# Taking the unread products and transposes out of TensorE's program, in a two-layer streaming encoder step

## The chip, the cores and the metric

One core of one Trainium2 chip runs the whole program. The metric is the device time in microseconds (us) of one execution. Several runs of a kernel are summed up by their median. One more execution is taken by the hardware profiler, and all rows below are from that one.

## The reference, cut to what matters

Two groups of tokens go through the same weights: 256 frames of a new stream and 8 running streams of 16 frames, 384 tokens in all, with a model width of 1024. There are two layers. Each layer first mixes along time, then along channels. The channel mixer of layer 0 is dense; that of layer 1 sends each token to two of eight experts.

```
def mixer_layer(x, ...):
    h = rms_norm(x, norm_g)
    u = h @ w_in                                            # (tokens, 1536)
    a = u[:, :512] * sigmoid(u[:, 512:1024])
    c = silu(layer_norm(depthwise_conv31(a) + conv_b))
    z = (pool_means(u[:, 1024:]) - u[:, 1024:]) @ pool_w * pool_scale
    return x + concat(c, z) @ w_out
layer 0:  x = x + swiglu(rms_norm(x), wg, wu, wd)           # width 2816
layer 1:  logits = h @ router_w + router_b;  two best experts, softmax of the two
          x = x + sum_e gate_e * swiglu(h, wg[e], wu[e], wd[e])
return rms_norm(x), new states
```

## The kernel before

All arithmetic is fp32. To keep that accuracy at the rate of one pass, every weight tile and every activation is split in two parts, `hi` and `lo`, and a product is made of three matmuls (`product`, lines 350 to 354: hi·hi, hi·lo, lo·hi). A weight tile is 1 MB: SyncE loads it into one of six slots of `raw`, ScalarE writes `w_hi` (L328, L675), VectorE writes `w_lo` (L332). Each engine has its own program, written out by hand in order, and the engines are tied together by counting semaphores. TensorE runs what its program says, in that order, and waits where it finds a `wait_ge`.

The order of TensorE's program in a layer is this:

- `pe_hT` (L1462) transposes the normalized tokens `h` (shown as `ext`), one block of 128 tokens at a time, eight transposes each. It waits for `h_ready`, which VectorE gives at the end of `norm_row` (L987).
- Twelve column blocks j of `w_in` follow, 24 matmuls of 384 columns each. The first waits for `first_lo` or `lo_ready`, and for `hT_lo` (VectorE, L995). Block j=4 waits for `gated` (VectorE, L1003 and L1004).
- 31 taps of the depthwise convolution for two channel blocks (`conv_samples`, L1757). The other taps run on VectorE (L1029).
- `mix` (L1802, L1804) is the pooling product; `turn_y` (L1765) and `turn_back` (L1772) are transposes around the layer norm of the convolution, and wait for ScalarE (`y_ready`, L828 and L848; `yn_ready`, L803).
- `w_out` waits for `z_lo` (VectorE, L1224), then runs the output projection, matmuls of 512 columns.
- Layer 0 then runs the dense mixer. Layer 1 runs the router: `pe_xT` (L1475) transposes `x`, `logits` (L1489) multiplies by the router weights, and four small products with `tri` and `mean_w` (L1878, L1880) give each token its place in its expert. `gather` (L1673) picks the first expert's tokens by a one-hot matrix that VectorE makes (L1327). Then `mixture` runs the eight experts.

Between these steps TensorE's program holds matmuls and transposes whose output nobody reads. They go to a part of PSUM that is free at that moment, and signal nothing. Three helpers write them: `warm_f32` (transposes of the identity matrix, L1502), `keep_warm` (512 columns of a weight tile against itself, L1496) and `warm_mixers` (256 columns, L1810).

Of the kernel before, what the change touches and what calls it, by code (L numbers as in the profile page):

```python
# [15 lines left out]
P = 128  # L16
# [17 lines left out]
TILE = 2048  # L34
# [12 lines left out]
WIN_SLOT = [[0, 1, 2, 3, 4, 5], [0, 1, 2, 3, 5, 4]]  # L47
# [3 lines left out]
WOUT_SLOT = [0, 1, 4, 5]  # L51
# [31 lines left out]
GEN_WOUT = [[1] * 4, [8, 8, 9, 8]]  # L83
# [6 lines left out]
MOE_SLOT = [2, 3, 0, 1, 4, 5]  # L90
# [25 lines left out]
def build(nc, a):  # L116
    ctx = ExitStack()
    with ctx:
# [3 lines left out]
        def place(name, floats, dt=F32, offset=None, parts=P):  # L122
            o = at["next"] if offset is None else offset
            t = nc.alloc_sbuf_tensor_at(name, [parts, floats], dt, offset=base + o)
            if offset is None:
                at["next"] = (o + floats * 4 + 31) // 32 * 32
            at[name] = o
            return t

        def sem(name):  # L130
            return ctx.enter_context(nc.semaphore(name))
# [4 lines left out]
        w_hi = place("w_hi", 6 * TILE, F32R)  # L136
# [6 lines left out]
        ident = place("ident", P)  # L143
# [80 lines left out]
        ps = ctx.enter_context(nc.psum_tensor("ps", [P, 8, 512], F32))  # L224
# [11 lines left out]
        def p_sample(g, off, n):  # L236
            return pext(g)[:, PHIST + SEQ:].rearrange("p (s t) -> p s t", t=PSEG)[:, :, off:off + n]
# [22 lines left out]
        def state_rows(i):  # L260
            pooled, _, n = STATES[i]
            rows, seg = (PHIST, PSEG) if pooled else (CHIST, CSEG)
            return rows + seg * max(n - 1, 0)
# [50 lines left out]
        lo_ready = [sem(f"lo_ready{i}") for i in range(6)]  # L314
# [1140 lines left out]
        def _(pe):  # L1455
            def pe_hT(n, i):

                tb = TB_ORDER[i]
                pe.wait_ge(S["h_ready"], NTB * n + i + 1)
                for half in range(2):  # L1460
                    for k in range(4 * half, 4 * half + 4):
                        ins = pe.transpose(ps[:, ht_bank(tb, half), (k % 4) * P:(k % 4 + 1) * P],  # L1462
                                           h[:, tb * D + k * P:tb * D + (k + 1) * P], ident[:, :])
                    ins.then_inc(S["ht_done"], 1)
# [25 lines left out]
                                    start=k == 0, stop=k == KD - 1)  # L1490
                ins.then_inc(S["logits_done"], 1)

            def keep_warm(n, bank, s):

                for _ in range(n):
                    pe.matmul(ps[:, bank, :], w_hi[:, s * TILE:s * TILE + P], w_hi[:, s * TILE:s * TILE + 512],  # L1496
                              start=True, stop=True)

            def warm_f32(n, bank):

                for _ in range(n):
                    pe.transpose(ps[:, bank, 0:P], ident[:, :], ident[:, :])  # L1502

            pe.wait_ge(S["ident_loaded"], 16)

            def unit_gu(f, l, between=None):
# [169 lines left out]
                    ins.then_inc(S["x_turned"], 1)  # L1676

            for l in range(LAYERS):
                if l == 0:
                    warm_f32(10, 5)  # L1680
                else:
                    s = WIN_SLOT[l][0]
                    pe.wait_ge(lo_ready[s], GEN_WIN[l][s] + 1)
                for i in range(NTB):
                    pe_hT(2 * l, i)
                    if l:
                        keep_warm(4, 7, WIN_SLOT[l][0])
                    elif i < 2:
                        warm_f32(3, 5)
                if l == 0:  # L1690

                    pe.wait_ge(S["prm_loaded_sp"], 16 * LAYERS)
                    pe.wait_ge(S["prm_loaded_act"], 16 * PRM_ACT)
                    pe.wait_ge(S["prm_loaded_pool"], 16 * (len(PRM_ROWS) - PRM_ACT))
                    pe.transpose(ps[:, 6, 0:C_CW], prm_rows[0:C_CW, 0:P], ident[0:C_CW, 0:C_CW])
                    for i in range(LAYERS):
                        n = TAPS * NCB
                        ins = pe.transpose(ps[:, 6, C_CW + i * n:C_CW + (i + 1) * n],
                                           prm_rows[0:n, (1 + i) * P:(2 + i) * P], ident[0:n, 0:n])
                    ins.then_inc(S["prm_turned"], 1)  # L1700
                    warm_f32(10, 7)

                def states(i):
                    for c in range(NCB):
# [3 lines left out]
                for j in range(12):  # L1708
                    s, m = WIN_SLOT[l][j // 2], j % 2
# [58 lines left out]
                def turn_back(i):  # L1768

                    pe.wait_ge(S["yn_ready"], NTB * l + i + 1)  # L1770
                    for c in range(NCB):
                        ins = pe.transpose(ps[:, LN_BANK[i], c * P:(c + 1) * P], y_sb(i, c), ident[:, :])  # L1772
                    ins.then_inc(S["yn_turned"], 1)
# [25 lines left out]
                def mix(g):  # L1799
                    pe.wait_ge(S["st_copied"], NST * l + NPST + g + 1)  # L1800
                    pe.wait_ge(S["z_in"], 4 * l + g + 1)
                    pe.matmul(ps[:, Z_BANK[g], 0:SEQ], pool_w[:, g * P:(g + 1) * P],  # L1802
                              pext(g)[:, PHIST:PHIST + SEQ], start=True, stop=True)
                    pe.matmul(streams(ps[:, Z_BANK[g], SEQ:TOK]), pool_w[:, g * P:(g + 1) * P],  # L1804
                              p_sample(g, PHIST, DSEQ), start=True, stop=True).then_inc(S["z_done"], 1)
                def warm_mixers(n):

                    w = w_hi[:, WOUT_SLOT[0] * TILE:WOUT_SLOT[0] * TILE + 256]
                    for _ in range(n):
                        pe.matmul(ps[:, 4, 256:512], w[:, 0:P], w, start=True, stop=True)  # L1810
                mix(0)
                turn_y(0)
                mix(1)
                mix(2)
                mix(3)
                pe.wait_ge(lo_ready[WOUT_SLOT[0]], GEN_WOUT[l][0] + 1)
                warm_mixers(8)
                turn_back(0)
                warm_mixers(8)

                for g in range(NCB):
                    pe.wait_ge(S["z_lo"], 4 * l + g + 1)
# [16 lines left out]
                if l:  # L1839
                    pe.wait_ge(S["c_lo"], NTB * l + 3)  # L1840
                    w_out(2, 1, (0,), (0,))
                    pe.wait_ge(S["rw_ready"], 1)
                    logits(0)
                    w_out(2, 1, (1,), (0,)).then_inc(S["y_half"], 1)
                    pe_xT(1)
                    w_out(2, 1, (0,), (1,))
                    logits(1)
                    w_out(2, 1, (1,), (1,)).then_inc(S["y_blk"], 1)
                    s = MOE_SLOT[0]
                    pe.wait_ge(lo_ready[s], MAIN[0].uses(0) + 1)  # L1850
                    pe_xT(2, (0,))
                    keep_warm(2, 3, s)
                    pe_xT(2, (1,))
                    keep_warm(2, 3, s)
                    logits(2)
                    keep_warm(6, 5, s)
                if l == 0:
                    pe.wait_ge(S["c_lo"], NTB * l + 3)
                    w_out(2, 1).then_inc(S["y_blk"], 1)
# [19 lines left out]
            for tb in range(NTB):  # L1879
                ins = pe.matmul(ps[:, 3, (tb + 1) * NE:(NTB + 1) * NE], mean_w[:, :], mask[:, 0:(NTB - tb) * NE],  # L1880
                                start=False, stop=tb == NTB - 1)
            ins.then_inc(S["pos_done"], 1)
            keep_warm(4, 5, MOE_SLOT[0])
            gather()
            mixture(pe, pe_item)

# [204 lines left out]
```

## Time and profile before

| | |
|---|---|
| median of 3 runs | 1319.91 us (1319.18 to 1319.92) |
| the profiled execution's own time | 1319.54 us |
| its span in the profile | 1317.1 us |
| TensorE busy (PE) | 1285.4 us, 98% of the span |
| TensorE weight load (PEld, beside PE) | 1085.4 us |
| VectorE / ScalarE / GpSimd busy | 1009.1 / 804.9 / 144.2 us |
| bytes moved by DMA | 373.74 MB |

The span runs from the first to the last instruction. The execution's own time is 2.4 us longer: what lies around it. "Granted clock" (PEclk) is the share of full speed at which TensorE's clock ran; 1.00 is 2.4 GHz and 0.50 is 1.2 GHz. A row of matmuls gives the start, the time, the engine, the line and the tiles; the time of one matmul includes its way through the array, so rows of matmuls overlap, and the distance of two starts is what one costs.

### The profile page before, as it was taken

What the parts mean: (1) busy time and instruction counts of PE and PEld (TensorE: products, weight loads), DVE (VectorE), ACT (ScalarE), POOL (GpSimd) and SP (SyncE); (2) the same over time, 40 slices, a digit from 0 to 9 for tenths busy, and PEclk for the clock granted to TensorE, in tenths of its full rate; (3) what the DMA queues carried; (4) which work ended last, traced back from release to release, by engine and by line L of the source; (5) the groups of instructions that cost most, each with busy time, mean ns of one, the idle gap of its engine ahead of it and who ended that gap; (6) DMA issues with size and microseconds to landing.
All of it is one profiled execution on the core that took longest, in us unless ns stands there. A gap on an engine that the chain in (4) does not pass through costs nothing.

```text
span 1317.1 us, 15803 instructions
## 1 busy us (share of the span) xinstructions
PE 1285.4 (98%) x6228; PEld 1085.4 (82%) x6229; DVE 1009.1 (77%) x1056; ACT 804.9 (61%) x821; POOL 144.2 (11%) x169
## 2 busy tenths in 40 slices
PE   7999999999999999999999999999999999999995
PEld 7997888888888997878888888888888888888884
DVE  5997533333336898898988889889888898898895
ACT  5574422222224575577777777777777777777772
POOL 2382200000001274300000000000000000000120
PEclk9999999999999999999999999999999999999998
DMA  9235796333342125599999999999999999999991
GB/s 311 109 93 206 272 412 227 128 126 119 105 132 84 64 66 201 202 399 388 392 396 388 391 390 372 376 391 383 386 367 393 392 371 385 388 367 381 390 358 50
DMA packets 179664, 373.74 MB, mean 284 GB/s; under 512 B 7156, under 2 KB 59828, under 8 KB 179590
## 3 DMA queue, kind: packets, MB, share of 16 engines
q1 hardware_dynamic: 168022, 336.31, 70.2%
q0 software_dynamic: 9344, 34.26, 6.8%
q10 hardware_dynamic: 2224, 2.18, 0.5%
q8 instruction: 48, 0.79, 0.2%
q14 instruction: 26, 0.21, 0.0%
HBM read 345.89 MB, written 26.82 MB: 283 GB/s over the span
## 4 chain that ended last, share of the span: by engine, by line
PE 89%; DVE 4%; issue 3%; DMA 1%; SPq 1%; ACT 1%; POOL 0%; DVEq 0%; POOLq 0%; ACTq 0%
PE ps L352 27%; PE ps L354 27%; PE ps L353 27%; PE ps L1757 2%; DVE w_lo L332 2%; PE ps L1580 1%; DMA raw<-in_w_in 1%; SPq L324 1%; PE ps L1531 1%; PE ps L1612 0%; PE ps L1705 0%; PE ps L1673 0%; POOL ext L2038 0%; DVE x L1127 0%; PE ps L1765 0%
## 5 line engine op out<-in xcount | busy, mean ns | idle before, releaser
L332 DVE TENSOR_TENSOR w_lo<-raw,w_hi 128x2048 fp32r<-128x2048 f32 x308 | 704.3, 2291 | 129.2 <-ACT w_hi L675 75.2
L675 ACT ACTIVATE w_hi<-raw 128x2048 fp32r<-128x2048 f32 x264 | 506.0, 1918 | 137.2 <-PE ps L354 136.1
L352 PE MATMUL ps<-w_hi,xT_hi 128*128 128x512 f32 x704 | 279.7, 397 | 0.0
L354 PE MATMUL ps<-w_hi,xT_lo 128*128 128x512 f32 x704 | 274.9, 390 | 0.0
L353 PE MATMUL ps<-w_lo,xT_hi 128*128 128x512 f32 x704 | 274.2, 389 | 0.0
L354 PEld LDWEIGHTS ps<-w_hi,xT_lo 128*128 128x128 f32 x704 | 132.1, 188 | 28.6
L353 PEld LDWEIGHTS ps<-w_lo,xT_hi 128*128 128x128 f32 x704 | 132.4, 188 | 26.1
L352 PEld LDWEIGHTS ps<-w_hi,xT_hi 128*128 128x128 f32 x704 | 132.2, 188 | 25.7
L352 PE MATMUL ps<-w_hi,a_hi 128*128 128x512 f32 x360 | 141.4, 393 | 0.0
L354 PE MATMUL ps<-w_hi,a_lo 128*128 128x512 f32 x360 | 140.3, 390 | 0.0
L353 PE MATMUL ps<-w_lo,a_hi 128*128 128x512 f32 x360 | 140.1, 389 | 0.0
L352 PE MATMUL ps<-w_hi,mft_hi 128*128 128x512 f32 x352 | 137.0, 389 | 0.0
L354 PE MATMUL ps<-w_hi,mft_lo 128*128 128x512 f32 x352 | 137.0, 389 | 0.0
L353 PE MATMUL ps<-w_lo,mft_hi 128*128 128x512 f32 x352 | 136.9, 389 | 0.0
L1029 DVE SCALAR_TENSOR_TENSOR ps<-ext,prm,ps 128x128 f32<-128x128 f32 (+1 forms) x360 | 127.7, 442 | 0.6
L649 ACT ACTIVATE ft_hi<-ps 128x256 fp32r<-128x256 f32 x33 | 12.7, 384 | 185.6 <-PE ps L1531 185.6
L1069 DVE TENSOR_TENSOR ft_lo<-ps,ft_hi 128x256 fp32r<-128x256 f32 x33 | 14.0, 425 | 122.7 <-ACT ft_hi L649 122.7
L328 ACT ACTIVATE w_hi<-raw 128x2048 fp32r<-128x2048 f32 x52 | 98.8, 1917 | 4.9 <-DMA raw<-in_w_in 4.9
L354 PEld LDWEIGHTS ps<-w_hi,a_lo 128*128 128x128 f32 x360 | 67.6, 188 | 14.2
L353 PEld LDWEIGHTS ps<-w_lo,a_hi 128*128 128x128 f32 x360 | 67.6, 188 | 13.6
L352 PEld LDWEIGHTS ps<-w_hi,a_hi 128*128 128x128 f32 x360 | 67.6, 188 | 13.6
L353 PEld LDWEIGHTS ps<-w_lo,mft_hi 128*128 128x128 f32 x352 | 66.1, 188 | 13.7
(204 smaller groups left out, 1490.1 us busy)
## 6 DMA issues: line engine op xcount, KB each, us to landing
raw<-in_moe_w_down SPq DMA_DIRECT2D x88, 1024.0 KB, 7.9
raw<-in_moe_w_gate SPq DMA_DIRECT2D x80, 1024.0 KB, 7.7
raw<-in_moe_w_up SPq DMA_DIRECT2D x80, 1024.0 KB, 7.7
raw<-in_w_in SPq DMA_DIRECT2D x12, 1024.0 KB, 9.2
x_rows<-ext POOLq DMA_DIRECT2D x6, 2048.0 KB, 24.5
raw<-in_dense_w_gate SPq DMA_DIRECT2D x11, 1024.0 KB, 5.3
raw<-in_dense_w_up SPq DMA_DIRECT2D x11, 1024.0 KB, 5.6
raw<-in_dense_w_down SPq DMA_DIRECT2D x11, 1024.0 KB, 5.3
```

The costliest lines, as they stand in the source:

```text
L324: sp.dma_start(slot(raw, s).rearrange("p (k n) -> p k n", k=rows), src).then_inc(loaded[s], 16)
L328: act.activation(slot(w_hi, s), slot(raw, s), ACT.Copy).then_inc(hi_ready[s], 1)
L332: dve.tensor_tensor(slot(w_lo, s), slot(raw, s), slot(w_hi, s).bitcast(F32), ALU.subtract)\
L352: pe.matmul(out, lh, rh, start=start, stop=False)
L353: pe.matmul(out, lh, rl, start=False, stop=False)
L354: return pe.matmul(out, ll, rh, start=False, stop=stop)
L675: act.activation(slot(w_hi, s), slot(raw, s), ACT.Copy).then_inc(hi_ready[s], 1)
L1029: ins = dve.scalar_tensor_tensor(out=o, in0=src, scalar=w, in1=o, op0=ALU.mult, op1=ALU.add)
L1069: dve.tensor_tensor(ft_lo[:, b * FT:(b + 1) * FT], ps[:, f.bank(l), 0:FT], ft_hi[:, b * FT:(b + 1) * FT].bitcast(F32), ALU.subtract)\
L1531: ins = pe.transpose(ps[:, f.bank(l), i * P:(i + 1) * P], act_b[:, i * P:(i + 1) * P], ident[:, :])
L1580: ins = pe.transpose(ps[:, 4 + 2 * (c % 2), i * P:(i + 1) * P], fact[:, i * P:(i + 1) * P], ident[:, :])
L1757: ins = pe.matmul(streams(ps[:, 3, c * P:(c + 1) * P]), diag[i][:, j * P:(j + 1) * P], c_sample(c, j, DSEQ), start=j == 0, stop=j == TAPS - 1)
```

## The change

The three helpers go, and every call of them. Nothing else is taken out but one wait, `lo_ready` of the first `w_out` tile ahead of `warm_mixers`, which `w_out` itself still has. In all 84 instructions of TensorE leave its program: 26 transposes, 26 matmuls of 512 columns and 32 of 256 columns. No other engine's program changes.

```
-            def keep_warm(n, bank, s):
-                for _ in range(n):
-                    pe.matmul(ps[:, bank, :], w_hi[:, s * TILE:s * TILE + P], w_hi[:, s * TILE:s * TILE + 512],
-                              start=True, stop=True)
-            def warm_f32(n, bank):
-                for _ in range(n):
-                    pe.transpose(ps[:, bank, 0:P], ident[:, :], ident[:, :])
...
             for l in range(LAYERS):
-                if l == 0:
-                    warm_f32(10, 5)
-                else:
+                if l:
                     s = WIN_SLOT[l][0]
                     pe.wait_ge(lo_ready[s], GEN_WIN[l][s] + 1)
                 for i in range(NTB):
                     pe_hT(2 * l, i)
-                    if l:
-                        keep_warm(4, 7, WIN_SLOT[l][0])
-                    elif i < 2:
-                        warm_f32(3, 5)
...
                     ins.then_inc(S["prm_turned"], 1)
-                    warm_f32(10, 7)
...
-                def warm_mixers(n):
-                    w = w_hi[:, WOUT_SLOT[0] * TILE:WOUT_SLOT[0] * TILE + 256]
-                    for _ in range(n):
-                        pe.matmul(ps[:, 4, 256:512], w[:, 0:P], w, start=True, stop=True)
                 mix(0)
                 turn_y(0)
                 mix(1)
                 mix(2)
                 mix(3)
-                pe.wait_ge(lo_ready[WOUT_SLOT[0]], GEN_WOUT[l][0] + 1)
-                warm_mixers(8)
                 turn_back(0)
-                warm_mixers(8)
...
                     pe_xT(2, (0,))
-                    keep_warm(2, 3, s)
                     pe_xT(2, (1,))
-                    keep_warm(2, 3, s)
                     logits(2)
-                    keep_warm(6, 5, s)
...
             ins.then_inc(S["pos_done"], 1)
-            keep_warm(4, 5, MOE_SLOT[0])
             gather()
```

Three places show what TensorE's program holds before and after. First, the very start of it, from the first transposes to the first products of `w_in` (L1502 is `warm_f32`, L1462 `pe_hT`), before:

```order
L1502 MATMUL ps<-ident 128x128 x10
L1462 MATMUL ps<-ident,ext 128x128 x8
L1502 MATMUL ps<-ident 128x128 x3
L1462 MATMUL ps<-ident,ext 128x128 x8
L1502 MATMUL ps<-ident 128x128 x3
L1462 MATMUL ps<-ident,ext 128x128 x8
L1695 MATMUL ps<-ident,prm_rows 128x40
L1698 MATMUL ps<-ident,prm_rows 128x124 x2
L1502 MATMUL ps<-ident 128x128 x10
L352 MATMUL ps<-a_hi,w_hi 128x384
```

The same stretch of TensorE's program of the change, in which the parameters' transposes are L1678 and L1681:

```order
L1462 MATMUL ps<-ident,ext 128x128 x24
L1678 MATMUL ps<-ident,prm_rows 128x40
L1681 MATMUL ps<-ident,prm_rows 128x124 x2
L352 MATMUL ps<-a_hi,w_hi 128x384
L353 MATMUL ps<-a_lo,w_hi 128x384
```

The three groups of eight transposes now stand directly behind each other, and the first product directly behind the parameters' transposes. The waits stay where they were.

Second, TensorE at the start of layer 1, behind the last product of the dense mixer (L1496 is `keep_warm`), before:

```order
L354 MATMUL ps<-w_hi,ft_lo 128x512
L1462 MATMUL ps<-ident,ext 128x128 x8
L1496 MATMUL ps<-w_hi 128x512 x4
L1462 MATMUL ps<-ident,ext 128x128 x8
L1496 MATMUL ps<-w_hi 128x512 x4
L1462 MATMUL ps<-ident,ext 128x128 x8
L1496 MATMUL ps<-w_hi 128x512 x4
L352 MATMUL ps<-a_hi,w_hi 128x384
```

And the same place of the change:

```order
L353 MATMUL ps<-w_lo,ft_hi 128x512
L354 MATMUL ps<-w_hi,ft_lo 128x512
L1462 MATMUL ps<-ident,ext 128x128 x24
L352 MATMUL ps<-a_hi,w_hi 128x384
L353 MATMUL ps<-a_lo,w_hi 128x384
```

Twelve matmuls of 512 columns are gone from between and behind the transposes.

Third, TensorE from the router to the first expert in layer 1 (L1475 transposes, L1489 logits, L1878 and L1880 places, L1673 gather), before:

```order
L1475 MATMUL ps<-ident,x 128x128 x4
L1496 MATMUL ps<-w_hi 128x512 x2
L1475 MATMUL ps<-ident,x 128x128 x4
L1496 MATMUL ps<-w_hi 128x512 x2
L1489 MATMUL ps<-rw,xt 128x8 x8
L1496 MATMUL ps<-w_hi 128x512 x6
L1878 MATMUL ps<-mask,tri 128x32
L1880 MATMUL ps<-mask,mean_w 128x24
L1880 MATMUL ps<-mask,mean_w 128x16
L1880 MATMUL ps<-mask,mean_w 128x8
L1496 MATMUL ps<-w_hi 128x512 x4
L1673 MATMUL ps<-ext 128x128 x24
```

And of the change, with its own line numbers:

```order
L1475 MATMUL ps<-ident,x 128x128 x8
L1489 MATMUL ps<-rw,xt 128x8 x8
L1849 MATMUL ps<-mask,tri 128x32
L1851 MATMUL ps<-mask,mean_w 128x24
L1851 MATMUL ps<-mask,mean_w 128x16
L1851 MATMUL ps<-mask,mean_w 128x8
L1662 MATMUL ps<-ext 128x128 x24
```

Fourteen matmuls of 512 columns are gone; only the router's own small products stand ahead of the gather.

## Rows read from the trace of the kernel before

**Rows 1.** The page: busy time of each engine.

```profile
PE 1285.4 (98%) x6228; PEld 1085.4 (82%) x6229; DVE 1009.1 (77%) x1056; ACT 804.9 (61%) x821; POOL 144.2 (11%) x169
```

**Rows 2.** Timeline, TensorE, first 20 us: start, us, what [idle before <-releaser].

```profile
4.67 2.40 PE L1502 MATMUL ps<-ident 128*128 128x128 f32 x10 [4.67 <-DMA ident<-in_c_ident]
9.04 1.97 PE L1462 MATMUL ps<-ident,ext 128*128 128x128 f32 x8 [1.98 <-DVE ext L987]
...
13.10 1.97 PE L1462 MATMUL ps<-ident,ext 128*128 128x128 f32 x8 [1.44 <-DVE ext L987]
...
18.07 1.31 PE L1502 MATMUL ps<-ident 128*128 128x128 f32 x10
19.13 0.42 PE L352 MATMUL ps<-a_hi,w_hi 128*128 128x384 f32 x1
```

**Rows 3.** TensorE in four stretches of the start: length, busy (count), granted clock.

```profile
4.60:8.90 4.30, 2.40 (x10) 1.00 0.97 331
8.90:12.50 3.60, 2.61 (x11) 1.00 1.11 326
13.00:18.20 5.20, 5.11 (x23) 1.00 1.11 352
```

**Rows 4.** Timeline of VectorE and TensorE, ahead of the first product and of j=4.

```profile
17.02 2.48 DVE L995 TENSOR_TENSOR a_lo<-ps,a_hi 128x512 fp32r<-128x512 f32 x4
...
34.84 2.29 DVE L332 TENSOR_TENSOR w_lo<-raw,w_hi 128x2048 fp32r<-128x2048 f32 x1 [0.48 <-ACT w_hi L328]
...
37.81 0.41 PE L352 MATMUL ps<-a_hi,w_hi 128*128 128x384 f32 x1 [0.49 <-DVE ext L1004]
```

**Rows 5.** Timeline, TensorE and VectorE, ahead of `w_out` in layer 0.

```profile
93.95 0.66 PE L1772 MATMUL ps<-ident,ext 128*128 128x128 f32 x4 [0.48 <-ACT ext L803]
94.36 1.20 PE L1810 MATMUL ps<-w_hi 128*128 128x256 f32 x8
95.40 0.45 PE L352 MATMUL ps<-w_hi,a_hi 128*128 128x512 f32 x1
...
92.94 2.18 DVE L1224 SCALAR_TENSOR_TENSOR a_lo<-ps,prm,a_hi 128x384 fp32r<-128x384 f32 x4
```

**Rows 6.** Timeline, TensorE, start of layer 1.

```profile
413.43 1.03 PE L1462 MATMUL ps<-ident,ext 128*128 128x128 f32 x8
414.22 1.17 PE L1496 MATMUL ps<-w_hi 128*128 128x512 f32 x4
...
417.96 1.09 PE L1462 MATMUL ps<-ident,ext 128*128 128x128 f32 x8 [0.37 <-DVE ext L987]
...
420.45 0.41 PE L352 MATMUL ps<-a_hi,w_hi 128*128 128x384 f32 x1 [0.46 <-DVE a_lo L995]
```

**Rows 7.** Timeline, TensorE, router to gather.

```profile
539.84 1.85 PE L1489 MATMUL ps<-rw,xt 128*128 128x8 f32 x16
541.54 1.63 PE L1496 MATMUL ps<-w_hi 128*128 128x512 f32 x6
543.32 0.41 PE L1878 MATMUL ps<-mask,tri 128*128 128x32 f32 x2
...
545.74 5.60 PE L1673 MATMUL ps<-ext 128*128 128x128 f32 x48 [0.33 <-DVE ext L1327]
```

**Rows 8.** The chain of waits, pieces in layers 0 and 1: start, us, what.

```profile
94.61 0.95 PE ps L1810 x8
...
538.53 0.47 PE ps L1496 x2
...
551.38 0.61 ACT xT_hi L693
```

**Rows 9.** Stretches with long idle: length, PE, PEld, DVE, ACT, POOL, clock.

```profile
510.50:514.10 3.60, 1.94 (x10) 1.28 (x8) 1.97 (x4) 1.65 (x5) 0.00 (x0) 1.00 0.01 2
...
1303.00:1305.00 2.00, 0.00 (x0) 0.00 (x0) 1.71 (x3) 2.00 (x7) 0.00 (x0) 1.00 0.00 0
1305.00:1317.00 12.00, 0.00 (x0) 0.00 (x0) 4.40 (x8) 0.46 (x2) 0.89 (x1) 0.50 0.37 135
```

## The prediction, made before the changed kernel was run

> **What bounds the kernel now.** I read the page first: TensorE is busy for 1285.4 of 1317.1 us [rows 1]. Its products stand back to back in the dense mixer and in the experts, so the time is TensorE's own, plus the few places where it waits. Next I read the timeline around each removed group, for one question: what does the real instruction behind the group wait for? Last I read the granted clock where TensorE had little to do, since 84 instructions that compute nothing change the time either by the room they take or by the clock that they keep up.
>
> **What the removed work costs on the path.** By distance of starts it is about 15 us of TensorE: the 26 transposes some 5 us (ten take 2.40 us at the program's start and 1.31 at 18.07 us [rows 2]), the 26 matmuls of 512 columns 6 us (a pair is 0.47 us [rows 8]), the 32 of 256 columns 4 us (eight are 0.95 us on the chain [rows 8]). Nearly all of it lies in idle time that ends with another engine:
>
> - Start. The first real transposes waited 1.98 us more, and the second group 1.44 us, for VectorE's L987, behind the unread ones [rows 2]: no gain. The first product starts at 19.13 us, while VectorE's four L995 run from 17.02 to 19.50 us, 0.62 each; the product needs the third, 18.88 us [rows 2, 4]. Gain 0.25 us at most. It stops at j=4: TensorE waited 0.49 us there for VectorE, which came from the weight tile L332 at 34.84 us, fed by the loads [rows 4]. So the gain here is 0, and a delay of up to 0.49 + 0.25 = 0.7 us costs nothing either.
> - `w_out`. The first eight of `warm_mixers` end before ScalarE's L803, for which TensorE waits 0.48 us anyway. The second eight stand between `turn_back` and the first product, 94.36 to 95.40 us. But that product needs VectorE's L1224, which ends at 92.94 + 2.18 = 95.12 us [rows 5]. Gain 0.25 us, and the same in layer 1, whose rows repeat the pattern: 0.5 us.
> - Start of layer 1. TensorE waits after each group: 0.37 us ahead of the last transposes, 0.46 us ahead of the first product [rows 6]. Gain 0.
> - Router. The four groups end before VectorE's results: the gather waited 0.33 us for L1327 [rows 7]. The pair on the chain (0.47 us) is followed by transposes which need VectorE's last addition to `x`; I take at most 0.1 us here, and 0 in the sum.
>
> So the room that comes free is worth 0.5 us. The chain of waits alone would say 0.95 + 0.95 + 0.47 = 2.4 us [rows 8]; that is the upper bound.
>
> **What they did for the clock.** The column of the granted clock shows 1.00 for the whole start [rows 3], but the transposes contradict it: eight of the same shape take 1.97 us at 9.04 and at 13.10 us, and 1.03 us at 413.43 us [rows 2, 6]. So until about 18 us TensorE runs at the low level (1.2 GHz), and I price it by these rows, a factor of nearly 2. What it did before the clock rose: 2.40 us of transposes from 4.67 us and 2.61 us from 9 us, each followed by idle time, left the level low; then it worked for 5.11 of the 5.20 us from 13.0 to 18.2 us [rows 3], and the ten transposes at 18.07 us already take 1.31 us, not 2.40 [rows 2]. A restart at the low level thus costs half of a stretch of work between 2.6 and 5.1 us: 1.3 to 2.5 us, middle 1.9.
>
> The Trainium skill, "TensorE: Matmul & The Clock Gate", Part 4, says that transposes do not count as work for the clock. By it the unread transposes do nothing, the rise comes when it did, and the first term below is 0 and the sum 1.2 us lower. The trace disagrees: nothing but transposes ran before this rise. I go by the rows.
>
> When it falls: the matmuls are over by 1303 us, the clock is still 1.00 from there to 1305 and 0.50 afterwards [rows 9], so it falls within some 2.5 us of idle time. A stretch of 3.60 us with 1.94 us of work kept it [rows 9]. The places that lose their filling lie between these two:
>
> - **A, start.** The unread ten at 18.07 us go, and the three at 14.86 us. Of TensorE's work ahead of 18.2 us the unread three are missing, pauses until 18.9 us, and starts `w_in` at the low level. Cost 1.3 to 2.5 us, less the 0.7 us that is free there: 0.6 to 1.8, taken 1.2. Chance 0.85.
> - **B, start of layer 1.** From 413.43 to 420.45 us there remain three groups of transposes of about 1 us in 7.0 us [rows 6], a busy share of some 0.4; the pause ahead of the first product is 420.45 - 417.96 - 1.09 = 1.4 us. If the clock falls, the 24-matmul blocks behind start at the low level: 1.9 us. Chance 0.6. TensorE is back to back from there to the convolution, so nothing absorbs it.
> - **C, `w_out`, twice.** Only four transposes (0.66 us) remain between the pooling products and 95.15 us. The pause ahead of them grows from 0.48 us to some 1.4 (0.48 and the 0.95 of the unread eight), the one behind them is 0.6 us [rows 5, 8]; but products stand directly ahead. 1.9 us each, chance 0.25 each, not in the sum.
> - **D, router to gather.** From 541.54 us to the gather at 545.74 us only the small place products are left, which begin at 543.32 us, behind a pause of 1.8 us, and are followed by another; ahead of them stand the logits, which have 8 columns each [rows 7]. The gather is 5.60 us of back-to-back matmuls and would begin at the low level: 1.9 us. Chance 0.85. The chain goes from the gather over ScalarE's L693 to VectorE and the first expert's weights [rows 8], so the delay is passed on whole.
>
> Sum: A 1.2 + B 1.9 + D 1.9 - 0.5 = +4.5 us. The profiled execution has 1319.54 us, which gives 1324.0; the median stands 0.37 us above that execution, so I predict 1324.4 us. Behind D the experts start later but run the same products at the same distance, and no load is later against them.
>
> **The rivals.** A measurement of this kernel tells about 0.2% from no change, 2.6 us.
>
> - *The clock falls nowhere new* (0.18). No pause that is left is as long as the one at the end, the longest is 1.8 us. Only the late rise A stays: 1319.91 + 1.2 - 0.5 = 1320.6 us, no change. The skill's page, section "Why this matters for your kernels", asks only that no long idle gap stand between bursts of matmuls, and by that rule this would be the outcome; that no gap of such a length is left is what speaks for it. Against it speaks the fall at the end, so soon after the last product.
> - *The room is worth more* (0.04). If L1810 and the pair of L1496 really set the end of the chain, and the clock holds everywhere, the start included, the time is 1319.91 - 2.4 = 1317.5 us, on the edge of faster. It decides at `w_out`: only if VectorE's L1224 ends before 94.4 us is the whole 0.95 us gained. The rows have 95.12.
> - *Every place falls* (0.10). A at 1.8, B and D at 2.5, C twice at 1.9, less 0.5: +10.1, 1330.0 us.
> - *My forecast* (0.68): some of B and D, and sometimes one C. Its own range is 1322 (A and one fall, 0.6 + 1.9 - 0.5 = +2.0) to 1328 (all three and one C at 1.9: +4.5 + 1.9 = +6.4, with 1.8 more where stretches are the long ones).
>
> Range for 8 in 10: 1320.3 to 1328.3 us. It takes in nearly all of the first rival and leaves out the two ends. Chances: slower 0.73 (most of my forecast, and the case of every place), within 0.2% 0.24 (the first rival and the low edge of the forecast), faster 0.03.
>
> **What the changed profile would show.** The eight transposes at 413 us again 1.03 us long, but those at the gather not: forty-eight matmuls of L1662 in more than 7 us where they took 5.60, is D right. The first products of `w_in` some 0.32 us apart where it is 0.17 now, for 1.3 to 5 us, is A. A granted clock below 1.00 in a stretch from 418 to 425 us is B, in one from 95 to 99 or 495 to 499 us is C. `w_out` starting at 95.15 us after the shift by A is the 0.25 us. I am wrong if the granted clock stays at 1.00 from 20 to 1300 us: then the time is within 1 us of before. I am wrong in size, if a low stretch lasts longer than the 5 us seen at the start, because the work behind it is less dense.

## The result, and the profile after

The changed kernel takes 1325.55 us (median of 5 runs, 1325.33 to 1325.70), the kernel before 1319.78 us (5 runs, 1319.18 to 1319.92): 5.8 us slower, a ratio of 1.0045 with a 95% interval of 1.0032 to 1.0058. The forecast was 1324.4 us, slower, with a range of 1320.3 to 1328.3 us. The profiled execution has 1325.63 us and a span of 1323.1 us, 6.1 and 6.0 us above the one of before.

The page of the changed kernel shows less work on TensorE and a longer span, against 1285.4 us in [rows 1]:

```profile
PE 1278.9 (97%) x6144; PEld 1080.3 (82%) x6145; DVE 1008.5 (76%) x1056; ACT 804.6 (61%) x821; POOL 143.5 (11%) x169
```

Six stretches of the changed kernel (length, busy time and count of PE, PEld, DVE, ACT, POOL, then granted clock, DMA share, GB/s) show where the clock was:

```profile
20.00:95.00 75.00, 72.94 (x475) 72.09 (x473) 67.53 (x170) 47.76 (x108) 34.19 (x44) 1.00 0.42 135
95.00:418.00 323.00, 318.66 (x1457) 261.24 (x1455) 144.78 (x182) 107.60 (x146) 20.99 (x23) 1.00 0.53 185
418.30:425.00 6.70, 5.71 (x20) 5.34 (x21) 5.39 (x7) 4.79 (x4) 0.36 (x3) 0.50 0.48 110
425.10:544.40 119.30, 114.13 (x698) 105.90 (x696) 101.78 (x249) 68.77 (x143) 49.17 (x58) 1.00 0.35 122
544.60:554.60 10.00, 7.49 (x34) 7.43 (x35) 5.82 (x29) 1.73 (x2) 2.65 (x3) 0.50 0.23 90
554.80:1312.00 757.20, 752.37 (x3438) 621.99 (x3436) 669.12 (x400) 561.81 (x404) 28.28 (x25) 1.00 1.00 370
```

There are two new stretches at 0.50, the low level (1.2 GHz): one on the start of layer 1 (B), one from the router into the gather (D). At `w_out` (C) the clock stayed at 1.00 in both layers. At the very start (A) the column shows 1.00 throughout, as it did before [rows 3], and again the rows of the instructions say otherwise. TensorE's timeline there in the changed kernel:

```profile
19.19 0.66 PE L352 MATMUL ps<-a_hi,w_hi 128*128 128x384 f32 x1 [1.39 <-DVE a_lo L995]
19.65 0.52 PE L353 MATMUL ps<-a_lo,w_hi 128*128 128x384 f32 x1
19.97 0.52 PE L354 MATMUL ps<-a_hi,w_lo 128*128 128x384 f32 x1
...
21.89 0.52 PE L354 MATMUL ps<-a_hi,w_lo 128*128 128x384 f32 x1
22.21 0.37 PE L352 MATMUL ps<-a_hi,w_hi 128*128 128x384 f32 x1
22.42 0.33 PE L353 MATMUL ps<-a_lo,w_hi 128*128 128x384 f32 x1
22.59 0.34 PE L354 MATMUL ps<-a_hi,w_lo 128*128 128x384 f32 x1
```

The starts are 0.32 us apart until 22.21 us and 0.17 afterwards: the first nine products ran at the low level, and the rise falls in the tenth.

The rows that answer to [rows 5 to 7], TensorE's timeline of the changed kernel at `w_out` of layer 0, at the start of layer 1 and at the gather, give the shift at each place:

```profile
94.61 0.66 PE L1754 MATMUL ps<-ident,ext 128*128 128x128 f32 x4 [1.43 <-ACT ext L803]
96.04 0.47 PE L352 MATMUL ps<-w_hi,a_hi 128*128 128x512 f32 x1 [0.78 <-DVE a_lo L1224]
...
414.12 1.03 PE L1462 MATMUL ps<-ident,ext 128*128 128x128 f32 x8
...
418.64 1.97 PE L1462 MATMUL ps<-ident,ext 128*128 128x128 f32 x8 [1.29 <-DVE ext L987]
421.25 0.66 PE L352 MATMUL ps<-a_hi,w_hi 128*128 128x384 f32 x1 [0.65 <-DVE a_lo L995]
...
516.69 1.09 PE L1747 MATMUL ps<-ident,ext 128*128 128x128 f32 x8 [1.66 <-ACT ext L848]
...
545.75 0.64 PE L1849 MATMUL ps<-mask,tri 128*128 128x32 f32 x2 [1.71 <-DVE mask L1309]
...
546.20 1.43 PE L1851 MATMUL ps<-mask,mean_w 128*128 128x24 f32 x6
548.99 8.34 PE L1662 MATMUL ps<-ext 128*128 128x128 f32 x48 [1.36 <-DVE ext L1327]
557.08 0.48 PE L352 MATMUL ps<-w_hi,xT_hi 128*128 128x512 f32 x1
```

Of the kernel before, beside the lines in [rows 5 to 7]:

```profile
514.08 1.09 PE L1765 MATMUL ps<-ident,ext 128*128 128x128 f32 x8 [1.66 <-ACT ext L848]
...
543.56 0.81 PE L1880 MATMUL ps<-mask,mean_w 128*128 128x24 f32 x6
...
551.09 0.48 PE L352 MATMUL ps<-w_hi,xT_hi 128*128 128x512 f32 x1
```

| place | before, us | after, us | shift | step |
|---|---|---|---|---|
| `turn_back` and `w_out`, layer 0 | 93.95, 95.40 | 94.61, 96.04 | +0.66, +0.64 | A costs 0.66; the room at `w_out` gives 0.02 |
| first transposes of layer 1 | 413.43 | 414.12 | +0.69 | nothing in the dense mixer |
| `turn_y` of the later token blocks, layer 1 | 514.08 | 516.69 | +2.61 | B costs 1.9 |
| place products start | 543.32 | 545.75 | +2.43 | the room at the router gives 0.2 |
| gather starts | 545.74 | 548.99 | +3.25 | the place products at the low level cost 0.8 |
| first expert starts | 551.09 | 557.08 | +5.99 | the gather costs 2.7 more |
| span | 1317.1 | 1323.1 | +6.0 | the experts pass the delay on, all but 0.1 us |

The waits that the removed work had covered are now open in the rows: 0.48 us ahead of `turn_back` (for ScalarE) became 1.43, and of those for VectorE 0.37 us ahead of the third transposes became 1.29 and 0.33 us ahead of the gather 1.36. None of these three ends earlier. Only at the router did the awaited work move up: without the pairs the second group of transposes is still at +2.62 us, but the last logits start at 542.09 against 539.84 us, +2.25, and the place products at +2.43. From there to the end of the place products it is 1.05 us in the kernel before (543.32 to 544.37) and 1.88 in the changed one (545.75 to 547.63).

### The profile page after: what moved, and what is told of

The parts are those of the page before. It is cut to its first block, busy times and chain, and to the rows that moved or that the text cites. A ratio compares the mean times of both kernels' runs of the same rounds, so it can differ in the third digit from the quotient of the medians.

```text
span 1323.1 us, 15636 instructions
## 1 busy us (share of the span) xinstructions
PE 1278.9 (97%) x6144; PEld 1080.3 (82%) x6145; DVE 1008.5 (76%) x1056; ACT 804.6 (61%) x821; POOL 143.5 (11%) x169
## 4 chain that ended last, share of the span: by engine, by line
PE 90%; DVE 4%; issue 2%; ACT 1%; POOL 1%; DMA 1%; SPq 0%; POOLq 0%; DVEq 0%; ACTq 0%
PE ps L352 28%; PE ps L354 28%; PE ps L353 28%; PE ps L1739 2%; DVE w_lo L332 2%; PE ps L1569 1%; DMA x<-in_x_prompt 1%; POOL ext L2008 1%; PE ps L1662 1%; PE ps L1520 1%; PE ps L1601 0%; PE ps L1687 0%; DVE a_lo L1224 0%; PE ps L1462 0%; DVE a_lo L995 0%
## 5 line engine op out<-in xcount | busy, mean ns | idle before, releaser
L354 PEld LDWEIGHTS ps<-w_hi,mft_lo 128*128 128x128 f32 x352 | 66.1, 188 | 13.8
```

The lines of the kernel that those rows point to most:

```text
L354: return pe.matmul(out, ll, rh, start=False, stop=stop)
```

## The experiments

Theory: the time is lost by the granted clock alone, at places that can be told apart, and the room of the removed work is worth next to nothing. Rivals: a loss that all removed instructions share, in proportion to their number; a loss that work behind absorbs in part; and, for the means, what kind of filling holds the clock. All medians below are to be held against the kernel before on the same chip and in the same rounds: 1320.11 us for the first four kernels below (23 runs, 1319.26 to 1321.54), 1319.87 us for the router gone, the start gone and the two other fillings (32 runs, 1319.13 to 1321.57), 1320.03 us for the start of layer 1 gone and the two kernels with less filling (27 runs, 1319.31 to 1321.76). These spread wider than the runs of the result.

One thing beside the clock moves single executions, and the medians and spans below contain it. In the profiles of six of the eleven kernels TensorE stands at the last expert of layer 1, at the full clock, waiting for VectorE's L1097, behind a late weight tile. The kernel before and the changed one do not have this wait in their profiles. The largest is that of the kernel without the filling at the start of layer 1, TensorE and ScalarE:

```profile
1293.37 0.47 PE L352 MATMUL ps<-w_hi,mft_hi 128*128 128x512 f32 x1 [1.24 <-DVE mft_lo L1097]
1285.99 1.92 ACT L675 ACTIVATE w_hi<-raw 128x2048 fp32r<-128x2048 f32 x1 [2.91 <-DMA raw<-in_moe_w_down]
```

In the kernel before ScalarE waits 0.93 us for that tile and TensorE not at all:

```profile
1282.48 1.92 ACT L675 ACTIVATE w_hi<-raw 128x2048 fp32r<-128x2048 f32 x1 [0.93 <-DMA raw<-in_moe_w_down]
```

By the starts of the products this wait adds 1.5 us there, 1.0 us in the kernel with layer 1 put back and in the one with only the pairs gone, and 0.4 to 0.6 us in three others. So where it matters the price of a place is also given by rows: the shift of the products behind the place less that ahead of it.

### Only the matmuls ahead of `w_out` gone (C)

```
-                pe.wait_ge(lo_ready[WOUT_SLOT[0]], GEN_WOUT[l][0] + 1)
-                warm_mixers(8)
                 turn_back(0)
-                warm_mixers(8)
```

> Only the 32 matmuls of 256 columns ahead of w_out (two layers) are gone; all other unread work stands. Theory clock: between the pooling products and w_out TensorE idles some 2.2 of 3.6 us, but products stand right ahead, and the profile of the change kept the clock at 1.00 there, so it stays and the time is that of before, 1319.8 us within 0.3. The 0.5 us that I had counted as gain here does not come: in both profiles w_out starts 0.26 to 0.28 us after VectorE's L1224 ends. Rival: the clock falls here in part of the executions, 1.3 to 2.5 us each time, and the runs spread up to 1322 to 1324 us. Rival room: the chain showed 0.95 us of these matmuls in each layer, so 1317.9 us.

Measured: 1321.60 us (11 runs, 1319.57 to 1323.88), ratio 1.0010 (1.0001 to 1.0019). The rival is right that the clock can fall here: the runs spread over 4.3 us, and the profiled one (1321.78 us) caught it in layer 1, where it costs 1.6 us by rows. TensorE's timeline and two stretches of this kernel:

```profile
494.38 0.66 PE L1772 MATMUL ps<-ident,ext 128*128 128x128 f32 x4 [1.40 <-ACT ext L803]
495.81 0.47 PE L352 MATMUL ps<-w_hi,a_hi 128*128 128x512 f32 x1 [0.77 <-DVE a_lo L1224]
496.12 0.42 PE L353 MATMUL ps<-w_lo,a_hi 128*128 128x512 f32 x1
496.35 0.62 PE L354 MATMUL ps<-w_hi,a_lo 128*128 128x512 f32 x1
496.76 0.63 PE L352 MATMUL ps<-w_hi,a_hi 128*128 128x512 f32 x1
497.19 0.63 PE L353 MATMUL ps<-w_lo,a_hi 128*128 128x512 f32 x1
...
499.99 0.40 PE L354 MATMUL ps<-w_hi,a_lo 128*128 128x512 f32 x1
```

```profile
496.30:499.80 3.50, 3.50 (x10) 2.69 (x10) 3.50 (x10) 3.47 (x6) 1.73 (x3) 0.51 1.06 387
499.80:503.00 3.20, 3.20 (x16) 2.64 (x15) 3.20 (x9) 2.10 (x2) 3.20 (x1) 1.00 1.04 392
```

The products are 0.43 us apart instead of 0.23, and 10 stand in 3.5 us where the next 3.2 us hold 16. The clock fell although TensorE had been at work again for half a microsecond. My claim that it always stays, read from the one profile of the change, was wrong.

### One group put back at a time

Each of the next three is the changed kernel with one group of calls as in the kernel before, the start first:

```
-                if l:
+                if l == 0:
+                    warm_f32(10, 5)
+                else:
                     s = WIN_SLOT[l][0]
...
                     pe_hT(2 * l, i)
+                    if l == 0 and i < 2:
+                        warm_f32(3, 5)
...
                     ins.then_inc(S["prm_turned"], 1)
+                    warm_f32(10, 7)
```

> The change with the 26 unread transposes at the program's start put back; all other groups gone. Theory clock: the start costs only what its late rise adds less the slack at j=4, so 0.7 us come back: 1324.8 us. Rival even spread (the loss comes from something that all removed instructions share, such as another position of the program's code in memory, in proportion to their number): 26 of 84 back gives 1.8 us, 1323.7 us. Rival: the slack hides all, 1325.5 us.

Measured: 1324.34 us (6 runs, 1322.72 to 1327.19), ratio 1.0034 (1.0022 to 1.0046), 4.2 us above before. Its profile (1324.21 us) has no low stretch at the start of layer 1, but one on `w_out` of layer 0 and one at the gather. So with the same code at these places the clock falls in one execution and not in another, and the 1.5 us by which this is under the change's excess can't be given to the start alone. The interval, 1323.0 to 1326.2 us, holds all three forecasts: this kernel decides nothing between them.

The start of layer 1:

```
                     pe_hT(2 * l, i)
+                    if l:
+                        keep_warm(4, 7, WIN_SLOT[l][0])
```

> The change with the 12 unread matmuls of 512 columns at the start of layer 1 put back. Theory clock: no low stretch near 418 to 425 us, 1.9 us come back: 1323.6 us. Rival even spread: 12 of 84, 0.8 us, 1324.7 us. Rival: they take room on TensorE, 12 times 0.23 us are lost, 1328.2 us.

Measured: 1324.78 us (6 runs, 1323.45 to 1326.67), ratio 1.0034 (1.0022 to 1.0046). The profile (1325.16 us) shows 1.00 at the start of layer 1, again a low stretch on `w_out` of layer 0, and one at the gather. Only 1.1 us came back. The median stands at the even spread's 1324.7 us and not at the theory's 1323.6, and the interval holds both; what it decides against is the rival by which these matmuls take room (1328.2 us). By rows the start of layer 1 costs nothing here, against 1.9 us in the change, and `w_out` of layer 0 costs 1.6 us, which the change's profile does not have. In this profile the start is not at the low level either: products are 0.17 us apart from 18.78 us on.

The router:

```
                     pe_xT(2, (0,))
+                    keep_warm(2, 3, s)
                     pe_xT(2, (1,))
+                    keep_warm(2, 3, s)
                     logits(2)
+                    keep_warm(6, 5, s)
...
+            keep_warm(4, 5, MOE_SLOT[0])
             gather()
```

> The change with the 14 unread matmuls of 512 columns between router and gather put back. Theory clock: the gather's 48 matmuls take 5.6 us again where they took 8.3, and the place products are as before; 3.4 us come back: 1322.1 us. Rival even spread: 14 of 84, 1.0 us, 1324.5 us. Rival: the delay was absorbed behind by the first expert's weights in part, so less comes back, 1323.5 us.

Measured: 1322.05 us (11 runs, 1320.38 to 1323.98), ratio 1.0016 (1.0007 to 1.0025). Of the change's 5.8 us, 1.9 are left, so 3.8 came back, by 14 of 84 instructions. An even spread would give 1.0, a delay partly absorbed 2.0 (1323.5 us, just outside the interval). The clock was at 1.00 at all later places of its profile (1321.96 us); there the loss came from the start, where products are 0.32 us apart until 24.8 us: 1.9 us by rows, and 0.4 us more at the last expert.

### One group gone at a time

The kernel before with one group taken out prices each place by itself, in more runs. The router first; its diff is the one above with its signs turned.

> The kernel before with only the 14 unread matmuls between router and gather taken out; everything else stands. Theory clock: a low stretch begins ahead of the gather and lasts through it, gather 8.1 to 8.4 us instead of 5.6, place products some 0.6 us later; 1320.1 + 3.4 = 1323.5 us, no other low stretch before the end. Rival even spread: 1320.1 + 1.0 = 1321.1 us.

Measured: 1323.01 us (10 runs, 1321.75 to 1323.99), ratio 1.0023 (1.0013 to 1.0032): +3.1 us by the medians. No run is as fast as the slowest of before (1321.57 us). The profiled one (1322.14 us) is among the fastest of the ten; here the clock rose before the gather was over, which takes 7.5 us and not the 8.1 to 8.4 expected, and the place costs 2.3 us by rows. TensorE's group of the gather (line, operation, count, busy us and mean ns, idle before):

```profile
L1673 PE MATMUL ps<-ext 128*128 128x128 f32 x48 | 7.5, 332 | 1.4 <-DVE ext L1327 1.4
```

The start:

```
-                if l == 0:
-                    warm_f32(10, 5)
-                else:
+                if l:
...
-                    elif i < 2:
-                        warm_f32(3, 5)
...
-                    warm_f32(10, 7)
```

> The kernel before with only the 26 unread transposes at the program's start taken out. Theory clock: the rise comes later than the first product in most executions, by up to 6 us, half of which is lost, less 0.5 us of slack at j=4: 1320.8 us in the middle, single runs from 1320.1 to 1322.7. Rival: they do nothing, since transposes do not count, 1320.1 us in every run. Rival: their room on TensorE is worth something, 1319.8 us.

Measured: 1320.27 us (11 runs, 1319.34 to 1321.57), ratio 1.0003 (0.9994 to 1.0012): +0.4 us, not clear of nothing. The profiled run (1320.27 us) shows that the clock is touched nevertheless. TensorE's timeline at the first products:

```profile
19.39 0.34 PE L354 MATMUL ps<-a_hi,w_lo 128*128 128x384 f32 x1
19.57 0.35 PE L352 MATMUL ps<-a_hi,w_hi 128*128 128x384 f32 x1
...
20.02 0.52 PE L354 MATMUL ps<-a_hi,w_lo 128*128 128x384 f32 x1
20.34 0.52 PE L352 MATMUL ps<-a_hi,w_hi 128*128 128x384 f32 x1
...
22.90 0.48 PE L354 MATMUL ps<-a_hi,w_lo 128*128 128x384 f32 x1
23.22 0.34 PE L352 MATMUL ps<-a_hi,w_hi 128*128 128x384 f32 x1
```

Here the clock had risen early, behind the real transposes alone, and fell again in the pause ahead of the products: the level is low from about 19.8 to 23.2 us. By the starts of the products 1.5 us are lost there, and the wait ahead of j=4, which is gone, takes up 0.8.

The start of layer 1:

```
                     pe_hT(2 * l, i)
-                    if l:
-                        keep_warm(4, 7, WIN_SLOT[l][0])
-                    elif i < 2:
+                    if l == 0 and i < 2:
                         warm_f32(3, 5)
```

> The kernel before with only the 12 unread matmuls at the start of layer 1 taken out. Theory clock: in part of the executions a low stretch falls on the first products of layer 1 (1.5 to 2 us lost), in others none (the profiles of two kernels without these matmuls kept 1.00 there); median 1319.9 to 1321.8 us, single runs from 1319.3 up. Rival: it always falls, every run 1.9 us above before, 1321.8 us. Rival: no effect, 1319.9 us.

Measured: 1322.29 us (11 runs, 1319.86 to 1324.37), ratio 1.0016 (1.0007 to 1.0025): +2.3 us. Ten of the eleven runs are at 1321.0 us or above, against 2 of 27 of before, and one is not. Eight of the eleven have a mean granted clock of 0.994 or less, which none of the 27 has: the clock falls here in most executions, but not in all, since two of the four profiles without this filling (those with the start and with the router put back) keep 1.00 here. By rows the place costs 1.5 us in this profile; the other 1.5 us of its span are the wait at the last expert shown above. Stretches of the profiled run (1322.43 us):

```profile
417.00:421.00 4.00, 1.91 (x11) 1.70 (x12) 3.64 (x6) 2.80 (x4) 0.71 (x3) 0.88 0.82 174
421.00:426.00 5.00, 5.00 (x24) 5.00 (x23) 4.49 (x2) 2.08 (x2) 0.00 (x0) 0.76 0.03 8
426.00:430.00 4.00, 4.00 (x25) 4.00 (x24) 0.00 (x0) 0.00 (x0) 0.00 (x0) 1.00 0.02 4
```

Together the four single prices by medians are 0.4 + 2.3 + 1.5 + 3.1 = 7.3 us, where all of them gone cost 5.8.

### What kind of filling holds the clock

In the kernel before, the filling at the router is replaced by unread transposes:

```
-                    keep_warm(2, 3, s)
+                    warm_f32(4, 3)
                     pe_xT(2, (1,))
-                    keep_warm(2, 3, s)
+                    warm_f32(4, 3)
                     logits(2)
-                    keep_warm(6, 5, s)
+                    warm_f32(12, 5)
...
-            keep_warm(4, 5, MOE_SLOT[0])
+            warm_f32(8, 5)
```

> The kernel before with the 14 unread matmuls between router and gather replaced by 28 unread transposes of the identity matrix (4, 4, 12, 8 for 2, 2, 6, 4), which take about the same time of TensorE. Trace theory (the clock rose behind nothing but transposes at the start, so transposes hold it as well): no low stretch, 1320.1 us. Rival, as the Trainium skill has it (TensorE: Matmul & The Clock Gate, Part 4), which does not count transposes as work: the clock falls as with nothing there, 1323.5 us.

Measured: 1319.84 us (11 runs, 1319.18 to 1321.10), ratio 0.9999 (0.9990 to 1.0008): the time of before. Then by products of 8 columns, 15 of them in the same places:

```
+            def keep_narrow(n, bank):
+                for _ in range(n):
+                    pe.matmul(ps[:, bank, 0:8], ident[:, :], ident[:, 0:8], start=True, stop=True)
...
-                    keep_warm(6, 5, s)
+                    keep_narrow(7, 5)
```

> The kernel before with the 14 unread matmuls between router and gather replaced by 15 unread products of 8 columns each with a 128 by 128 fp32 stationary tile, the form of the router's own logits: TensorE is as busy by its rows, but nearly only with loading weights. Theory A (being busy by the rows is enough): no low stretch, 1320.1 us. Theory B (such small products do not hold the clock): the low stretch is as with nothing there, 1323.5 us.

Measured: 1322.75 us (11 runs, 1321.84 to 1324.38), ratio 1.0022 (1.0013 to 1.0031): the time of nothing there. The same stretches (length, PE, PEld, DVE, ACT, POOL, clock) with transposes:

```profile
541.50:545.00 3.50, 3.17 (x27) 2.69 (x25) 3.27 (x11) 1.77 (x1) 0.58 (x1) 1.00 0.00 0
545.00:551.00 6.00, 5.62 (x49) 5.65 (x50) 3.52 (x21) 0.60 (x1) 2.07 (x2) 1.00 0.39 150
```

And with products of 8 columns:

```profile
538.00:541.50 3.50, 3.50 (x33) 3.41 (x31) 3.06 (x9) 2.59 (x3) 0.55 (x1) 1.00 0.01 6
541.50:545.00 3.50, 3.43 (x26) 3.34 (x26) 2.78 (x10) 2.16 (x2) 0.21 (x1) 0.83 0.00 0
545.00:551.00 6.00, 6.00 (x31) 6.00 (x31) 3.61 (x23) 0.00 (x0) 1.77 (x3) 0.53 0.30 96
```

TensorE is busier by its rows in the second (3.43 of 3.50 us against 3.17). Part of that is the low level itself, which makes the rows longer, but it holds ahead of the fall too: from 541.5 to 543.5 us, both at 1.00, it is 1.93 of 2.00 us against 1.73. The clock falls all the same. These two kernels also say that it is neither the number of instructions nor their place in the code that costs: both have as many as before or more.

### Less filling

Only the two pairs around the last transposes of `x` gone, the six and the four kept:

```
                     pe_xT(2, (0,))
-                    keep_warm(2, 3, s)
                     pe_xT(2, (1,))
-                    keep_warm(2, 3, s)
                     logits(2)
                     keep_warm(6, 5, s)
```

> The kernel before with only the two pairs of unread matmuls around the last transposes of x taken out; the six behind the logits and the four ahead of the gather stand. Theory clock: the pairs' work is not needed, since transposes and w_out stand right ahead: 1319.9 us, and the pair on the chain, 0.47 us, gives nothing or up to 0.1 us. Rival: the pairs are needed as well, because the logits behind them are of the narrow form that did not hold the clock; low stretch at the gather, 1321.5 to 1323 us.

Measured: 1320.55 us (11 runs, 1318.94 to 1322.40), ratio 1.0002 (0.9993 to 1.0011). The medians do not part from before, but the runs do: five are from 1318.94 to 1319.63 us and five from 1320.93 to 1322.40 (1.0 us of the profiled one is the wait at the last expert). The profiled one is the slowest (1322.36 us), with a granted clock of 0.53 from 541.5 to 545 us and 0.70 from 545 to 551 us. So without the pairs the clock falls in part of the executions, already at the logits; where it holds, the lowest run is 0.2 us under the lowest of all kernels before, which is no gain that can be told, though it is the size of the 0.2 us that the place products gained in the changed kernel.

Only the first eight matmuls ahead of `turn_back` gone, in both layers, the eight behind it kept:

```
                 pe.wait_ge(lo_ready[WOUT_SLOT[0]], GEN_WOUT[l][0] + 1)
-                warm_mixers(8)
                 turn_back(0)
                 warm_mixers(8)
```

> The kernel before with only the first eight of the unread matmuls ahead of turn_back taken out in each layer; the second eight, between turn_back and w_out, stand. Theory clock: a pause of 1.4 us between work on both sides does not let the clock fall, so 1319.9 us and no run above 1321.6. Rival: it is the long pause ahead of turn_back that lets it fall, then as with all sixteen gone, 1321.6 us with runs to 1323.9.

Measured: 1320.09 us (11 runs, 1319.25 to 1320.88), ratio 1.0002 (0.9993 to 1.0011). No run is above 1320.88 us, and the profiled one (1319.64 us) keeps 1.00 in both layers, though the pause ahead of `turn_back` is 1.52 us. Of the sixteen, the eight behind `turn_back` suffice in these runs. No kernel beat the one before.

## Why the prediction was right, point by point

- **The way and the size.** Slower, 1324.4 us forecast against 1325.55: the mechanism was the forecast one, and places A, B and D ran at the low level in the profiled run as the sum has them. The row-by-row account above closes within 0.1 us of the difference of the spans. That the forecast comes so close is in part luck: A came out 0.5 us under its term, D 1.7 us over, and the room gave 0.3 us less than was counted on, and C, which the experiments show to fall in some executions, was absent from this profile.
- **A, taken 1.2 us, measured 0.66** in the profile of the change, within the stated 0.6 to 1.8. Alone it is 0.4 us by the medians, and 1.9 us by rows in the kernel with the router put back, above the range. By the starts of the products the low level cost 1.4 us until the rise; at j=4, where the wait of 0.49 us is gone, 0.77 us of it were taken up. That is the prediction's free 0.7 by another sum: of its 0.25 us ahead of the first product nothing was seen, which started 0.06 us later than before. Its chance of 0.85 can't be checked by medians. Of the four profiles without the filling, the rise is late in two (the changed kernel and the one with the router put back); in the start-gone kernel the clock had risen and fell again, a way that I had not named; in the one with layer 1 put back it had risen and stayed.
- **B, taken 1.9 us at a chance of 0.6**: 1.9 us in the profile of the change, 1.5 by rows in that of the kernel with it alone gone (2.3 by medians). The size was right. The chance was rather too low: most of the eleven runs by their times and clocks, though two of four profiles.
- **C, a chance of 0.25 in each layer and left out of the sum**: absent from the profile of the change, +1.5 us by the medians when its filling alone is gone, at 1.6 us for one fall, so about one fall in most executions by the times. Over the five profiles without this filling it fell at three of ten places (layer 1 once, layer 0 twice), which agrees with 0.25. The times say that the chance was too low, the profiles do not settle it. In the change's own five runs, which lie within 0.4 us of each other, I can't say how often it fell.
- **D, taken 1.9 us, measured 3.6**: the term that was mis-sized. The step was "the gather ... would begin at the low level: 1.9 us", priced by the start's 2.6 to 5.1 us of work. The low stretch held from 544.6 to beyond 554.6 us: the gather lost 2.7 us, and the place products ahead of it, which I had priced at nothing, 0.8. The sign that I had named for an error of size, a low stretch longer than 5 us, came true here: about 10 us. The rise came no sooner although the gather is back to back from 548.99 us on. Alone the place costs 3.1 us.
- **The room, taken -0.5 us, measured 0.0 at `w_out` and -0.2 at the router.** The step that failed is "the product needs VectorE's L1224, which ends at 95.12 us: gain 0.25". L1224 of the changed kernel:

```profile
93.60 2.18 DVE L1224 SCALAR_TENSOR_TENSOR a_lo<-ps,prm,a_hi 128x384 fp32r<-128x384 f32 x4
```

  `w_out` starts 0.28 us behind its end with the unread matmuls in between (95.12 to 95.40 us) and 0.26 us without them (95.78 to 96.04): the distance was not room. The rival by which the chain's 0.95 + 0.95 us at `w_out` were worth something falls with it; of the pair's 0.47 us, which I had put at 0 in the sum, the router gave 0.18, a figure that the kernel with the router gone repeats (5.21 us from the transposes to the place products, 5.39 before).
- **The rival in which the clock falls nowhere new** is refuted: the clock fell at the router in every profile without the filling, with no pause longer than 1.71 us. The Trainium skill, "TensorE: Matmul & The Clock Gate", section "Why this matters for your kernels", asks that no long idle gap stand between bursts of matmuls; none was left here, and the clock fell all the same, so the measurement decides against taking that as enough.
- **Transposes.** The kernel with transposes at the router settles it for this form: its median is that of before, its slowest run is 1321.10 us, and its profile keeps 1.00. The Trainium skill, "TensorE: Matmul & The Clock Gate", Part 4, says that transposes do not count as work for the clock; the trace disagrees. With products of 8 columns in these places the clock fell. I had mentioned that form for D without drawing the price from it.

What stays open: why the single prices add to 7.3 us by medians and all together give 5.8. Two things go some way. C's 1.5 us are in the single prices and not in the profile of the change, and without them the rest is 5.8; and the wait at the last expert stands in the single kernels' profiles and not in the change's. By rows the four single profiles give 0.8 + 1.5 + 1.6 + 2.3 = 6.2 us. I can't show that C was absent from the change's other four runs, nor why that weight tile is late in some executions; it may also be what spreads the runs of the kernel before (1319.13 to 1321.76 us beside the experiments, all with a mean granted clock of 0.995 or 0.996, against 1319.18 to 1319.92 beside the change). So each sum of medians carries 1 us or so.

## What to carry to other kernels

Before you remove work whose result nobody reads, ask what it costs (the distance of its neighbours' starts, against when the awaited engine is done) and what it keeps up: filling in the shade of another engine's result (while TensorE would wait for it anyway) cost at most 0.2 us here, and without it the work behind ran at half the clock for 3 to 10 us. Price such a place by the work that follows it, not by the work that is missing: it was cheap at the start (0.4 us), where a wait behind it took up 0.8 us, and dear ahead of a gather that the whole kernel waits for (3.1 us). Look at several executions, since with the same code the clock falls in one and not in the next, and look in the rows for another wait before you give a median to the clock.

## What the runs showed of the hardware

- The column of the granted clock reads 1.00 for the first part of a program even where the instructions run at the low level: products 0.32 us apart in the changed kernel until 22.2 us, 0.17 afterwards. Until the first change of level the rows have to be trusted, not the column.
- With 8-column products between the real work TensorE was busy for 3.50 of 3.50 us and then 1.93 of 2.00 us by its rows at 1.00, and still went down to the low level (0.83, then 0.53 in the next windows), while with 128-column transposes it was busy for 3.50 and 1.73 us and kept 1.00.
- After a fall the low level outlasted dense work: in the changed kernel from 544.6 to 554.6 us, 5.6 us of it back-to-back gather.
- In the kernel without the matmuls ahead of `w_out` the clock fell 0.5 us after TensorE had resumed dense products (495.81 to 496.35 us): a pause is paid for by what comes behind it.
